# The opening of a two-layer-stack kernel: other order of loads and splits, filling products

## Chip, core and metric

The kernel runs on one core of a Trainium2 chip. The metric is the device time of one execution in microseconds (us), less is better. Before the change three runs gave 2031.55, 2033.75 and 2034.03 us, a median of 2033.75 us.

## What is computed

One launch computes a stack of transformer-like blocks on 256 tokens of width 1024, all in float32. The first block conditions its input on a vector `c` (and the context on `c_ctx`):

```
mod  = silu(c)     @ w_mod + b_mod        # 9 rows of 1024: shift, scale, gate for three sub-layers
modc = silu(c_ctx) @ w_mod + b_mod
ada_in(x, mod, j, g) = rmsnorm(x, g) * (1 + scale_j) + shift_j
xc = xc + 0.5 * gate * rmsnorm(swiglu(ada_in(xc, modc, 0, ...), w_in, w_out))   # context, first
x  = x  + 0.5 * gate * rmsnorm(swiglu(ada_in(x,  mod,  0, ...), w_in, w_out))   # then the latent
... mLSTM and pooling mixer, a second swiglu, then two layers of a second block (swiglu, mixer, swiglu)
```

The change touches only the first microseconds: the shift and scale of the context's first `ada_in`, and the first products of its swiglu with `ffn_w_in` (gate and up columns).

## The kernel before

Five engines run their own instruction streams and meet at semaphores. TensorE (PE) does all products. Weights come from HBM as units of 1 MB, loaded by SyncE (class `Sync`, line 724) into a ring of four raw buffers; the order of the units is the order in which `Tables.walk` lists them, and unit n waits until the buffer of unit n-4 has been read. A weight unit for a product has two **subtiles** of 128 x 1024 elements. Each subtile is split in two parts of lower precision whose sum is the weight: ScalarE (ACT) copies it rounded to `whi` (line 1533, `Scalar.fill`), VectorE (DVE) subtracts to `wlo` (line 2133, `Vector.fill`). Inputs are split in the same way (`cTh` and `cTl` for the context). `Tensor.sub_w` (line 968) does one subtile: it waits for `wlo` of it, and for each of 4 column groups and 2 row chunks issues three products of 256 columns, whi·high, whi·low, wlo·high: 24 products, recorded on line 910 (the helper `mm`).

Ahead of it stands the modulation. A modulation block is 512 columns of `w_mod`, loaded as two units (the first and second 512 rows). PE multiplies each unit unsplit with silu(c): four products with 32 stationary columns and 512 moving columns, each into its own 32 rows of a bank (`Tensor.mod`, line 1027; the profile shows 8 matmuls, two for each in float32). DVE adds the bias (`modr`, line 2277, `Vector.mod`), PE turns the row into columns (`settle`, line 1044, the rows `bank<-selm,modr`), DVE makes `modc` (shift) or `gcol` (scale) of it.

The text names four modulation blocks B1 to B4 in the order of `MODS` and their two units B1a, B1b and so on. B1 and B2 are shift and scale of the first half of the 1024 columns of the input, B3 and B4 those of the second half. Weight units are W1 to W4 in the order of `OPENING`: W1 (column group 0) and W2 (group 1) need the first half of the input, W3 and W4 the second half. Their subtiles are S1 to S8, two in each unit.

The order before, by queue:

- Loads: B1a B1b B2a B2b W1 B3a B3b B4a B4b W2 W3 W4 (`Tables.opening`, from line 305). B4b, four after W1, waits for both `wlo` splits of W1.
- PE (`Tensor.first_block`, line 1131): B1, B2, transposes of the normalised context with `settle` of B1 and B2 between, B3, S1, B4 with `settle` of B3, S2, `settle` of B4, then S3 to S8.
- ACT (line 1767): silu, sums of squares, normalised context `zc`; then for each half of the input: two `whi` splits, the wait for shift and scale, the scaling of one token tile (`full`, line 1604) and the rounding of both (`cTh`, line 1587). `stream` then goes on with the splits of S5 and later.
- DVE (line 2475): for each half: `modr`, two `wlo` splits, `gcol`, the scaling of the other token tile (line 2246), `cTl` (line 2201); the semaphore `xt_done` counts these.

From S1 on nothing else stands between PE and the rest of the kernel: every later phase follows in PE's program order.

Of the kernel before, what the change touches and what calls it, by code (L numbers as in the profile page):

```python
# [15 lines left out]
NRAW, NSPL = 4, 23  # L16
# [60 lines left out]
MODS = (0, 2, 1, 3, 6, 7, 8, 9, 4, 5, 12, 13, 10, 11, 14, 15, 16, 17)  # L77
EARLY, MIDDLE = 10, 14
PARTS = (10, 11, 12, 13, 16, 17)
OPENING = ((0, 0), (1, 0), (0, 1), (1, 1))  # L80
# [9 lines left out]
class Tables:  # L90
# [96 lines left out]
    def mod(self, nb, bank=None):  # L187
        self.take("mod", nb, bank=bank)
        self.mod_units[nb] = len(self.units)
        for kh in range(2):  # L190
            self.mod_read[len(self.units)] = (nb, kh, len(self.mod_units))
            self.unit([(slice(0, 2048), 4, self.I["w_mod"][kh * 512:kh * 512 + 512, nb * 512:nb * 512 + 512].rearrange("(k p) n -> p k n", p=128))], 0, 0)
        self.settle()
        self.open = nb
# [13 lines left out]
    def settle(self, bank=None):  # L208
        if self.open is not None:
            for s in range(mod_banks(self.open)):  # L210
                self.take("mod2", self.open, s, bank=bank)
            self.open = None
# [91 lines left out]
    def opening(self, wg, wu):  # L304


        self.mod(MODS[0])
        self.mod(MODS[1])
        for i in (2, 3):
            self.take("sh0", i, 0)  # L310
        self.settle()
        for i in (2, 3):
            self.take("sh0", i, 1)
        for g, kh in OPENING:
            rows, c = slice(kh * 512, kh * 512 + 512), g * 256
            if not kh:
                self.first["up", "c", g] = 2 * g
            self.unit([(n, 4, w[rows, c:c + 256].rearrange("(k p) n -> p k n", p=128)) for n, w in enumerate((wg, wu))], 1024, 2)
            if g == kh == 0:
                self.mod(MODS[2], 0)  # L320
                self.settle(5)
                self.mod(MODS[3], 3)
                self.settle(0)
                for b, key in ((1, (0, 0)), (2, (0, 1)), (4, (1, 0)), (3, (1, 1))):
                    self.take("up", "c", *key, bank=b)
            for v in range(2):
                if kh and v:
                    b, n = self.bank["up", "c", g, 1]
                    self.spent.append((b, n + 1))
                else:  # L330
                    self.inner += 1
                    self.spent.append((None, self.inner))
# [551 lines left out]
class Tensor:  # L884
# [80 lines left out]
            if each:  # L965
                each()

    def sub_w(self, q, key, s, xT, ntok, nsub, kk, width):

        m = self.m  # L970
        hi, lo = xT
        nf, per = width // 128, 512 // ntok
        wh, wl = self.split(q)
        for f in range(nf):
            if s == 0 and f % per == 0:
                self.bank(*key, f // per)
            b = self.t.bank[(*key, f // per)][0]
            o = m.psum[b][:, (f % per) * ntok:(f % per + 1) * ntok]
            for k in range(kk):
                kc, c = s * kk + k, slice(k * width + f * 128, k * width + f * 128 + 128)  # L980
                fin = s == nsub - 1 and k == kk - 1
                self.mm(o, wh[:, c], hi[:, kc, 0:ntok], kc == 0 and f % per == 0, False)
                self.mm(o, wh[:, c], lo[:, kc, 0:ntok], False, False)
                ins = self.mm(o, wl[:, c], hi[:, kc, 0:ntok], False, fin)
                if fin and (f % per == per - 1 or f == nf - 1):
                    ins.then_inc(m.full[b], 1)
                elif k == kk - 1 and f == nf - 1:
                    ins.then_inc(m.wsub_spent, 1)

    def turned(self, key, half, src):  # L990
        bank, full = self.bank(*key, half)
        for c in range(4):
            k = 4 * half + c
            ins = self.e.transpose(bank[:, c * 128:c * 128 + 128], src[:, k * 128:k * 128 + 128], self.m.ident[:, :])  # L994
        ins.then_inc(full, 1)
# [29 lines left out]
            self.e.wait_ge(self.m.xt_done, self.ready[i] - (s == 0))  # L1025

    def mod(self):
        m, e = self.m, self.e
        n, nb = self.nmod, MODS[self.nmod]
        u0 = self.t.mod_units[nb]  # L1030
        if n == 0:
            e.wait_ge(m.c_silu, 1)
        bank, full = self.bank("mod", nb)
        for kh in range(2):
            e.wait_ge(m.raw_in[(u0 + kh) % NRAW], self.t.raw_value[u0 + kh])
            for k in range(4):
                ins = self.mm(bank[32 * k:32 * k + 32, :], m.sct[:, 4 * kh + k, :], m.raw[:, (u0 + kh) % NRAW, k * 512:k * 512 + 512],
                              kh == 0, kh == 1)
            ins.then_inc(full if kh else m.mod_half, 1)
            if kh == 0:  # L1040
                self.settle()
        self.nmod += 1

    def settle(self):

# [85 lines left out]
    def first_block(self):  # L1131
        m, e = self.m, self.e
        cT, xT = (m.cTh, m.cTl), (m.xTh, m.xTl)
        self.mod()
        self.mod()
        e.wait_ge(m.ld_ident, 16)
        for half in range(2):
            for i in range(2):
                e.wait_ge(m.normed, 2 * i + half + 1)
                self.turned(("sh0", 2 + i), half, m.zc[:, i, :])  # L1140
                self.settle()
        self.nn, self.nx = 4, 4
        self.mod()
        for n, (g, kh) in enumerate(OPENING):
            e.wait_ge(m.xt_done, 4 if kh else 2)
            for v in range(2):
                self.sub_w(2 * n + v, ("up", "c", g), 2 * kh + v, cT, 256, 4, 2, 512)
                if n == 0:
                    if v == 0:
                        self.mod()  # L1150
                    else:
                        self.settle()

        def ahead_c(g):
            if 4 <= g < EARLY:
                self.mod()
        self.hidden("c", cT, 2, ahead_c, lambda g: None, between={
            4: lambda: self.shape_z(("sh0", 0), 0), 7: lambda: self.shape_z(("sh0", 1), 1), 12: lambda: self.summed(10)})
        self.own(2, 0)
        self.own(2, 1)  # L1160
        self.hidden("x", xT, 0, lambda g: None, self.beside, 6, {(1, 2 * NG - 6 + 5): lambda: self.shape_z(("sh1", 0), 0)},
                    {12: lambda: self.summed(12)})
        self.latent()
        self.renewed(2)
        order = [(("wo1", half), 2 * kh + v, 2 * (1 - kh) + v) for kh in (1, 0) for half in range(2) for v in range(2)]
        self.product([("wo1", 0), ("wo1", 1)], xT, 2, 4, 2, 512, self.mixed, tail=6, order=order, hooks={
            (0, 3): lambda: self.heads("ml", m.Mh, 1), (0, 5): self.settle, (1, 7): lambda: self.shape_z(("sh", 1, 0), 0)})
        self.ffn(1, xT, lambda i: self.shape_z(("sh", 1, i), i), lambda: self.shape_x(("sh", 2, 0), 0), 6, 6, (5, 4))
# [325 lines left out]
class Scalar:  # L1494
# [272 lines left out]
    def first_block(self):  # L1767
        m, e = self.m, self.e
# [8 lines left out]
        for i in range(2):  # L1777
            self.n.rstd += 1
            e.wait_ge(m.rstd, self.n.rstd)
            for half in range(2):  # L1780
                c = slice(half * 512, half * 512 + 512)
                e.activation(m.zc[:, i, c], m.xc[:, i, c], ACT.Copy, scale=st[i][:, 3:4]).then_inc(m.normed, 1)
        for half in range(2):
            self.force(2 + 2 * half)
            self.modulated(half)
            self.modulated(2 + half)
            self.shift(("sh0", 2), half, 0, 1, m.cTh, 0)
            self.shifted(("sh0", 3), half, m.cTh, 1)
# [11 lines left out]
        for u in range(2 * NG):  # L1800
            self.force(self.used + 1)
            if u == NG - 1:
                for i in range(2):
                    bank, _ = self.filled("dn", "c", 0, 0, i)
# [297 lines left out]
class Vector:  # L2102
# [372 lines left out]
    def first_block(self):  # L2475
        m, e = self.m, self.e
# [7 lines left out]
        self.mod()  # L2484
        self.normalize()
        for half in range(2):
            if half:
                self.mod()
            self.mod()
            self.force(2 + 2 * half)  # L2490
            self.settle()
            self.evacuated("mod2", half, 0)
            self.evacuated("mod2", 2 + half, 0)
            self.shift(("sh0", 3), half, 0, 1)
            for i in range(2):
                self.shifted(m.cTl, m.cTh, i, (half,))
        self.stream(8, between={5: lambda: self.hide("c", 0)})
        self.hide("c", 1)
        for g in range(2, NG):
# [560 lines left out]
```

## Time and profile before

| | |
|---|---|
| median of three runs | 2033.75 us (2031.55 to 2034.03) |
| profiled execution, its own time | 2034.56 us |
| its span, first to last instruction | 2032.7 us |
| mean granted TensorE clock | 0.997 |
| PE busy | 1994.2 us, 98% of the span |
| DVE / ACT / POOL busy | 66% / 54% / 4% |
| HBM read | 390.04 MB, 192 GB/s over the span |

A row of a timeline gives start and duration in us, then engine, line, operation, output<-inputs and count, and in brackets the idle time of that engine just before and what ended it. The granted clock is a share of TensorE's full speed.

### The profile page before, as it was taken

Reading aid. Unit: us, or ns where it says so; the run is one execution under the profiler, and the core shown is the slowest. Engines: PE = TensorE matmul, PEld = TensorE weight load, DVE = VectorE, ACT = ScalarE, POOL = GpSimd, SP = SyncE. Lnnn points to the kernel's source line nnn. Section 1 sums busy time; section 2 is a strip of 40 time slices with the busy share of each in tenths; the row PEclk is TensorE's granted clock in tenths of the full one; section 3 lists DMA queues with packets and bytes.
Section 4 is the critical chain, followed back from the end, with each engine's and each line's share of the span. In section 5 each row is a group of like instructions: output and inputs, shape, how many; then the busy total and the mean of one; then the engine's idle time right before and its main releaser. Section 6 shows DMA issues by size and latency. Waiting matters only on the chain.

```text
span 2032.7 us, 27622 instructions
## 1 busy us (share of the span) xinstructions
PE 1994.2 (98%) x10892; PEld 1687.8 (83%) x10892; DVE 1351.2 (66%) x2199; ACT 1104.4 (54%) x1722; POOL 74.1 (4%) x151
## 2 busy tenths in 40 slices
PE   7999999999989999999999999999999999999998
PEld 5988899987768888888897788888888897788887
DVE  4457676666777556655598897655665587987652
ACT  4344466445565446554646766545654646666552
POOL 0000000001010000000100000000000100000000
PEclk9999999999999999999999999999999999999999
DMA  9797755674257746655533466555755534457551
GB/s 340 250 305 257 236 189 178 208 266 156 99 187 246 229 157 217 205 180 206 198 125 127 145 227 218 184 170 160 239 179 197 204 120 149 142 190 235 186 184 45
DMA packets 281906, 392.91 MB, mean 193 GB/s; under 512 B 9612, under 2 KB 175932, under 8 KB 281648
## 3 DMA queue, kind: packets, MB, share of 16 engines
q1 hardware_dynamic: 277616, 379.62, 56.8%
q0 software_dynamic: 3184, 9.02, 1.3%
q10 hardware_dynamic: 976, 2.49, 0.3%
q8 instruction: 87, 1.43, 0.3%
q14 instruction: 43, 0.35, 0.0%
HBM read 390.04 MB, written 1.05 MB: 192 GB/s over the span
## 4 chain that ended last, share of the span: by engine, by line
PE 83%; DVE 6%; issue 4%; ACT 3%; DMA 2%; POOL 1%; SPq 0%; DVEq 0%; POOLq 0%; ACTq 0%
PE bank L946 20%; PE bank L948 20%; PE bank L947 20%; PE bank L910 20%; DMA raw<-in_ffn_w_in 2%; DVE wlo L2133 1%; PE bank L1086 1%; DVE junk L2832 1%; ACT whi L1533 1%; PE bank L994 1%; DVE wlo L2138 1%; ACT whi L1538 0%; DVE tm L2989 0%; ACT full L1604 0%; ACT junk L1593 0%
## 5 line engine op out<-in xcount | busy, mean ns | idle before, releaser
L2133 DVE TENSOR_TENSOR wlo<-raw,whi 128x1024 fp32r<-128x1024 f32 x360 | 435.0, 1224 | 272.3 <-ACT whi L1533 270.2
L1533 ACT ACTIVATE whi<-raw 128x1024 fp32r<-128x1024 f32 x360 | 376.3, 1058 | 381.4 <-PE bank L948 223.6
L946 PE MATMUL bank<-whi,xTh 128*128 128x512 f32 (+1 forms) x1344 | 528.7, 393 | 6.0 <-issue 3.6
L948 PE MATMUL bank<-whi,xTl 128*128 128x512 f32 (+1 forms) x1344 | 520.7, 387 | 0.0
L947 PE MATMUL bank<-wlo,xTh 128*128 128x512 f32 (+1 forms) x1344 | 520.0, 387 | 0.0
L2138 DVE SCALAR_TENSOR_TENSOR wlo<-raw,cols,whi 128x512 fp32r<-128x512 f32 (+2 forms) x608 | 407.1, 722 | 149.9 <-ACT whi L1538 146.6
L1538 ACT ACTIVATE whi<-raw,cols 128x512 fp32r<-128x512 f32 (+2 forms) x608 | 385.6, 696 | 147.0 <-PE bank L948 110.1
L946 PEld LDWEIGHTS bank<-whi,xTh 128*128 128x128 f32 x1344 | 252.6, 188 | 59.7 <-issue 7.2
L948 PEld LDWEIGHTS bank<-whi,xTl 128*128 128x128 f32 x1344 | 252.4, 188 | 52.3
L947 PEld LDWEIGHTS bank<-wlo,xTh 128*128 128x128 f32 x1344 | 252.8, 188 | 49.0 <-issue 0.5
L910 PE MATMUL bank<-xTh,whi 128*128 128x256 f32 x696 | 197.9, 284 | 0.0
L910 PE MATMUL bank<-xTl,whi 128*128 128x256 f32 x696 | 196.9, 283 | 0.0
L910 PE MATMUL bank<-xTh,wlo 128*128 128x256 f32 x696 | 196.9, 283 | 0.0
L946 PE MATMUL bank<-whi,hThb 128*128 128x512 f32 x352 | 138.0, 392 | 0.0
L948 PE MATMUL bank<-whi,hTlb 128*128 128x512 f32 x352 | 137.1, 389 | 0.0
L947 PE MATMUL bank<-wlo,hThb 128*128 128x512 f32 x352 | 137.0, 389 | 0.0
L910 PEld LDWEIGHTS bank<-xTh,whi 128*128 128x128 f32 x696 | 133.5, 192 | 1.2 <-issue 1.0
L910 PEld LDWEIGHTS bank<-xTl,whi 128*128 128x128 f32 x696 | 133.5, 192 | 0.4 <-issue 0.2
L910 PEld LDWEIGHTS bank<-xTh,wlo 128*128 128x128 f32 x696 | 133.5, 192 | 0.0
L910 PE MATMUL bank<-cTh,whi 128*128 128x256 f32 x392 | 113.1, 288 | 0.7 <-DVE cTl L2201 0.7
L910 PE MATMUL bank<-cTh,wlo 128*128 128x256 f32 x392 | 111.6, 285 | 0.0
L910 PE MATMUL bank<-cTl,whi 128*128 128x256 f32 x392 | 111.5, 285 | 0.0
(375 smaller groups left out, 2447.6 us busy)
## 6 DMA issues: line engine op xcount, KB each, us to landing
raw<-in_w_in SPq DMA_DIRECT2D x68, 1024.0 KB, 5.2
raw<-in_ffn_w_in SPq DMA_DIRECT2D x132, 512.0 KB, 5.8
raw<-in_ffn_w_gate SPq DMA_DIRECT2D x88, 512.0 KB, 4.1
raw<-in_ffn_w_up SPq DMA_DIRECT2D x88, 512.0 KB, 5.1
raw<-in_ffn_w_down SPq DMA_DIRECT2D x40, 1024.0 KB, 5.0
raw<-in_w_mod SPq DMA_DIRECT2D x36, 1024.0 KB, 5.6
raw<-in_ffn_w_out SPq DMA_DIRECT2D x30, 1024.0 KB, 5.7
raw<-in_w_out SPq DMA_DIRECT2D x12, 1024.0 KB, 5.1
```

The source lines that it names most:

```text
L910: return self.e.matmul(o, lhsT, rhs, start=start, stop=stop, skip_group_check=True)
L946: e.matmul(o, hi[:, kc, sl], wh[:, c], start=at == 0 and k == 0, stop=False)
L947: e.matmul(o, hi[:, kc, sl], wl[:, c], start=False, stop=False)
L948: ins = e.matmul(o, lo[:, kc, sl], wh[:, c], start=False, stop=fin)
L994: ins = self.e.transpose(bank[:, c * 128:c * 128 + 128], src[:, k * 128:k * 128 + 128], self.m.ident[:, :])
L1086: ins = e.transpose(bank[:, (2 * c + i) * 128:(2 * c + i + 1) * 128], htok[:, 2 * (g % 2) + i, c * 128:c * 128 + 128], m.ident[:, :])
L1533: e.activation(wh, raw, ACT.Copy).then_inc(m.whi_done, 1)
L1538: ins = e.activation(wh[:, c], raw[:, c], ACT.Copy, scale=m.cols[:, a + k:a + k + 1])
L2133: e.tensor_tensor(wl, raw, wh.bitcast(F32), ALU.subtract).then_inc(m.wlo_done, 1)
L2138: ins = e.scalar_tensor_tensor(out=wl[:, c], in0=raw[:, c], scalar=m.cols[:, a + k:a + k + 1], in1=wh[:, c].bitcast(F32), op0=ALU.mult, op ...
L2832: ins = e.scalar_tensor_tensor(out=y[:, c, :], in0=m.uC[:, c, j:j + 256], scalar=w_, in1=y[:, c, :], op0=ALU.mult, op1=ALU.add)
```

## The change

Only the opening is reordered, and products with no use for the result are put into PE's stream.

- Loads: W2 now stands ahead of B4: B1 B2 W1 B3 W2 B4 W3 W4. The ring puts B4a behind the two `wlo` splits of W1, and W3 behind the reading of B3b.
- ACT: for the first half one `whi` split stands ahead of the scaling instead of two, for the second half three.
- DVE: for the first half the scaling and `cTl` stand ahead of the two `wlo` splits. For the second half: `modr` of B3, `wlo` of S3, `settle` of B3, `wlo` of S4, `modr` and `settle` of B4, scaling.
- PE: the halves of the modulation blocks are issued apart (`mod_rows`), and 28, 6, 6 and 10 filling products (`warm`: 32 stationary and 256 moving columns, operands `sct`, written to banks that are overwritten later) stand after B1a, after B1b, ahead of B2b and ahead of B3a. S1 goes in three passes (`first_sub`): all eight whi·high products, all eight whi·low, then B3b, then the eight wlo·high. S2 follows, then B4a, the first half of S3, B4b, the second half of S3, `settle` of B4, S4, and S5 to S8 after the wait for the second half of the input.

```diff
@@ Tables.opening
             if g == kh == 0:
                 self.mod(MODS[2], 0)
                 self.settle(5)
-                self.mod(MODS[3], 3)
-                self.settle(0)
+            if g == 1 and kh == 0:
+                self.mod(MODS[3], 0)
+                self.settle(5)
...
@@ Tensor
+    def first_sub(self, cT):
...
+        e.wait_ge(m.whi_done, 1)
+        e.wait_ge(m.pair_hi, 2)
+        products(wh, cT[0], 0)
+        e.wait_ge(m.xt_done, 2)
+        products(wh, cT[1], 1)
+        self.mod_rows(MODS[2], 1).then_inc(m.full[self.t.bank["mod", MODS[2]][0]], 1)
+        self.nmod = 3
+        self.split(0)
+        products(wl, cT[0], 2).then_inc(m.wsub_spent, 1)
...
+        def warm(b, n):
+            for k in range(n):
+                self.mm(m.psum[b][32 * (k % 4):32 * (k % 4) + 32, 0:256], m.sct[:, k % 8, :], m.sct[:, :, :].rearrange("p k s -> p (k s)"), True, True)
...
+        self.mod_rows(MODS[0], 0).then_inc(m.mod_half, 1)
+        warm(idle, 28)
+        self.mod_rows(MODS[0], 1).then_inc(m.full[mods[0]], 1)
+        self.nmod = 1
+        warm(idle, 6)
+        self.mod_rows(MODS[1], 0).then_inc(m.mod_half, 1)
+        self.settle()
+        e.wait_ge(m.ld_ident, 16)
+        turned(0, 0)
+        warm(idle, 6)
+        self.mod_rows(MODS[1], 1).then_inc(m.full[mods[1]], 1)
...
+        self.evacuated("mod2", MODS[0], 0)
+        warm(self.t.bank["mod2", MODS[0], 0][0], 10)
+        self.bank("mod", MODS[2])
+        self.mod_rows(MODS[2], 0).then_inc(m.mod_half, 1)
+        self.first_sub(cT)
+        self.settle()
+        self.sub_w(1, ("up", "c", 0), 1, cT, 256, 4, 2, 512)
+        self.bank("mod", MODS[3])
+        self.mod_rows(MODS[3], 0).then_inc(m.mod_half, 1)
...
+        self.sub_w(2, ("up", "c", 1), 0, cT, 256, 4, 2, 512, mid=last_rows)
+        self.settle()
+        self.sub_w(3, ("up", "c", 1), 1, cT, 256, 4, 2, 512)
+        e.wait_ge(m.xt_done, 4)
@@ Scalar.first_block
         for half in range(2):
-            self.force(2 + 2 * half)
+            self.force(1 + 3 * half)
             self.modulated(half)
@@ Vector.first_block
         for half in range(2):
+            self.mod()
             if half:
+                self.force(3)
+                self.settle()
+                self.force(4)
                 self.mod()
-            self.mod()
-            self.force(2 + 2 * half)
             self.settle()
...
             for i in range(2):
                 self.shifted(m.cTl, m.cTh, i, (half,))
+            self.force(2)
```

## Rows read from the trace of the kernel before

**Rows 1.** The page's first part: engine, busy us (share), instructions.
```profile
PE 1994.2 (98%) x10892; PEld 1687.8 (83%) x10892; DVE 1351.2 (66%) x2199; ACT 1104.4 (54%) x1722; POOL 74.1 (4%) x151
```

**Rows 2.** The chain that ended last, 20 to 46 us: start, us, what.
```profile
26.97 1.31 DVE cTl L2201 x2
...
28.32 17.68 PE bank L910 x131
```

**Rows 3.** Windows: PE, PEld, DVE, ACT, POOL busy, PEclk, DMA share, GB/s.
```profile
30.00:32.00 2.00, 2.00 (x11) 2.00 (x11) 0.00 (x0) 0.00 (x0) 0.00 (x0) 0.50 1.06 371
```

**Rows 4.** Timeline of PE in the opening: start, us, what, idle before.
```profile
12.66 1.94 PE L910 MATMUL bank<-raw,sct 128*32 128x512 f32 x8 [3.84 <-DMA raw<-in_w_mod]
...
15.26 1.93 PE L910 MATMUL bank<-raw,sct 128*32 128x512 f32 x8 [0.66 <-DMA raw<-in_w_mod]
...
18.92 1.93 PE L910 MATMUL bank<-raw,sct 128*32 128x512 f32 x8
...
21.73 1.12 PE L910 MATMUL bank<-selm,modr 128*128 128x2 f32 x8
...
24.15 1.07 PE L910 MATMUL bank<-raw,sct 128*32 128x512 f32 x8
...
26.57 1.06 PE L910 MATMUL bank<-raw,sct 128*32 128x512 f32 x8 [1.36 <-DMA raw<-in_w_mod]
...
31.61 0.41 PE L910 MATMUL bank<-cTl,whi 128*128 128x256 f32 x1
...
31.82 0.41 PE L910 MATMUL bank<-cTh,wlo 128*128 128x256 f32 x1
...
32.55 0.28 PE L910 MATMUL bank<-cTl,whi 128*128 128x256 f32 x1
...
32.67 0.28 PE L910 MATMUL bank<-cTh,wlo 128*128 128x256 f32 x1
...
38.83 0.95 PE L910 MATMUL bank<-selm,modr 128*128 128x2 f32 x8
...
45.48 0.28 PE L910 MATMUL bank<-cTh,whi 128*128 128x256 f32 x1
```

**Rows 5.** Timeline of ACT in the opening.
```profile
21.10 2.00 ACT L1533 ACTIVATE whi<-raw 128x1024 fp32r<-128x1024 f32 x2 [2.04 <-DMA raw<-in_ffn_w_in]
...
24.77 1.50 ACT L1604 ACTIVATE full<-bank,modc,gcol 128x128 f32<-128x128 f32 x4 [1.67 <-issue]
...
36.09 2.01 ACT L1533 ACTIVATE whi<-raw 128x1024 fp32r<-128x1024 f32 x2 [8.63 <-DMA raw<-in_ffn_w_in]
...
40.13 1.51 ACT L1604 ACTIVATE full<-bank,modc,gcol 128x128 f32<-128x128 f32 x4 [2.03 <-issue]
...
42.73 4.01 ACT L1533 ACTIVATE whi<-raw 128x1024 fp32r<-128x1024 f32 x4
```

**Rows 6.** Timeline of DVE in the opening.
```profile
20.99 0.69 DVE L2277 TENSOR_TENSOR modr<-bank,brow 128x512 f32<-128x512 f32 x1 [3.30 <-PE bank L910]
...
22.19 2.36 DVE L2133 TENSOR_TENSOR wlo<-raw,whi 128x1024 fp32r<-128x1024 f32 x2 [0.37 <-ACT whi L1533]
...
24.46 0.22 DVE L2341 SCALAR_TENSOR_TENSOR gcol<-bank,cols 128x4 f32<-128x4 f32 x2
...
43.81 4.63 DVE L2133 TENSOR_TENSOR wlo<-raw,whi 128x1024 fp32r<-128x1024 f32 x4 [0.18 <-ACT whi L1533]
```

**Rows 7.** Timeline of SyncE's DMA issues: start, us, what.
```profile
24.57 0.37 SPq L724 DMA_DIRECT2D raw<-in_w_mod  x1
...
53.78 0.37 SPq L724 DMA_DIRECT2D raw<-in_w_mod  x1
```

**Rows 8.** DMA issues in those two moments: KB each, us to landing.
```profile
raw<-in_w_mod SPq DMA_DIRECT2D x1, 1024.0 KB, 7.5
...
raw<-in_w_mod SPq DMA_DIRECT2D x1, 1024.0 KB, 5.1
```

**Rows 9.** Waits of SyncE's queue, 10 to 60 us: total, times, longest.
```profile
SPq L724 <- DVE wlo L2133: 21.2, 6, 5.6
```

More of the change, by code:

```diff
@@ L966, in product_w, with products, sub_w @@
                 each()
-    def sub_w(self, q, key, s, xT, ntok, nsub, kk, width):
+    def first_sub(self, cT):
+        m, e, key = self.m, self.e, ("up", "c", 0)
+        wh, wl = (w[self.t.slot[0]] for w in (m.wh, m.wl))
+        banks = [self.bank(*key, i)[0] for i in range(2)]
+        def products(w, x, n):
+            for f in range(4):
+                o = banks[f // 2][:, f % 2 * 256:f % 2 * 256 + 256]
+                for k in range(2):
+                    ins = self.mm(o, w[:, k * 512 + f * 128:k * 512 + f * 128 + 128], x[:, k, 0:256], n == k == f % 2 == 0, False)
+            return ins
+        e.wait_ge(m.whi_done, 1)
[7 more added lines that the diff above has]
+        products(wl, cT[0], 2).then_inc(m.wsub_spent, 1)
+    def sub_w(self, q, key, s, xT, ntok, nsub, kk, width, mid=None):
         m = self.m
@@ L988, in sub_w @@
                     ins.then_inc(m.wsub_spent, 1)
+            if mid and f == 1:
+                mid()
     def turned(self, key, half, src):
@@ L1027, in mod @@
     def mod(self):
[L1028 to L1032, printed above, removed]
+        m, nb = self.m, MODS[self.nmod]
         bank, full = self.bank("mod", nb)
         for kh in range(2):
[L1035 to L1039, printed above, removed]
+            self.mod_rows(nb, kh).then_inc(full if kh else m.mod_half, 1)
             if kh == 0:
@@ L1042, in mod, with mod_rows @@
         self.nmod += 1
+    def mod_rows(self, nb, kh):
+        m, u = self.m, self.t.mod_units[nb] + kh
+        bank = m.psum[self.t.bank["mod", nb][0]]
+        self.e.wait_ge(m.raw_in[u % NRAW], self.t.raw_value[u])
+        for k in range(4):
+            ins = self.mm(bank[32 * k:32 * k + 32, :], m.sct[:, 4 * kh + k, :], m.raw[:, u % NRAW, k * 512:k * 512 + 512], kh == 0, kh == 1)
+        return ins
     def settle(self):
@@ L1133, in first_block @@
         cT, xT = (m.cTh, m.cTl), (m.xTh, m.xTl)
-        self.mod()
-        self.mod()
-        e.wait_ge(m.ld_ident, 16)
[L1137 to L1141, printed above, removed]
-        self.nn, self.nx = 4, 4
-        self.mod()
-        for n, (g, kh) in enumerate(OPENING):
-            e.wait_ge(m.xt_done, 4 if kh else 2)
-            for v in range(2):
[L1147 to L1152, printed above, removed]
+        mods = [self.t.bank["mod", nb][0] for nb in MODS[:4]]
@@ new lines, in warm, with turned @@
+        def warm(b, n):
+            for k in range(n):
+                self.mm(m.psum[b][32 * (k % 4):32 * (k % 4) + 32, 0:256], m.sct[:, k % 8, :], m.sct[:, :, :].rearrange("p k s -> p (k s)"), True, True)
+        def turned(i, half):
+            e.wait_ge(m.normed, 2 * i + half + 1)
+            self.turned(("sh0", 2 + i), half, m.zc[:, i, :])
+        idle = self.t.bank["sh0", 3, 1][0]
+        e.wait_ge(m.c_silu, 1)
+        self.mod_rows(MODS[0], 0).then_inc(m.mod_half, 1)
+        warm(idle, 28)
@@ new lines, in first_block @@
+        self.mod_rows(MODS[0], 1).then_inc(m.full[mods[0]], 1)
[3 more added lines that the diff above has]
+        self.settle()
+        e.wait_ge(m.ld_ident, 16)
+        turned(0, 0)
+        warm(idle, 6)
+        self.mod_rows(MODS[1], 1).then_inc(m.full[mods[1]], 1)
+        self.nmod = 2
+        turned(1, 0)
+        self.settle()
+        turned(0, 1)
+        turned(1, 1)
+        self.nn, self.nx = 4, 4
+        self.evacuated("mod2", MODS[0], 0)
@@ new lines, in first_block, with last_rows @@
+        warm(self.t.bank["mod2", MODS[0], 0][0], 10)
[6 more added lines that the diff above has]
+        self.mod_rows(MODS[3], 0).then_inc(m.mod_half, 1)
+        def last_rows():
+            self.mod_rows(MODS[3], 1).then_inc(m.full[mods[3]], 1)
+            self.nmod = 4
+        self.sub_w(2, ("up", "c", 1), 0, cT, 256, 4, 2, 512, mid=last_rows)
@@ L1154, in ahead_c @@
+        self.settle()
+        self.sub_w(3, ("up", "c", 1), 1, cT, 256, 4, 2, 512)
+        e.wait_ge(m.xt_done, 4)
+        for n, (g, kh) in enumerate(OPENING[2:]):
+            for v in range(2):
+                self.sub_w(4 + 2 * n + v, ("up", "c", g), 2 + v, cT, 256, 4, 2, 512)
         def ahead_c(g):
@@ L2486, in first_block @@
         for half in range(2):
+            self.mod()
             if half:
+                self.force(3)
+                self.settle()
+                self.force(4)
                 self.mod()
-            self.mod()
-            self.force(2 + 2 * half)
             self.settle()
```

## The prediction

> **What bounds the kernel now.** I read the engine shares first: PE is busy 1994.2 of 2032.7 us, so it sets the time wherever it has work [rows 1]. Then the chain of waits over the opening: before 28.3 us it runs through ACT and DVE (scaling, then `cTl`), and from 28.32 us it is PE alone [rows 2]; the windows of the opening show PE full and, from 30 to 32 us, its granted clock at 0.50, the lower of its two levels (1.2 GHz), while the loads move 371 GB/s [rows 3]. From S1 on every instruction of PE follows in one program order, and the ring of loads is paced by PE and the splits. So a change here is worth what it moves the moment from which PE has no more gaps. I take the start of S5 as that mark: 45.48 us before [rows 4], since S5 to S8 and all behind them are the same instructions in the same order. The profiled execution took 2034.56 us (span 2032.7, so 1.86 around it); the runs' median is 2033.75, 0.81 lower. I work the difference out in the profiled execution and apply it to the median.
>
> **What PE could save.** PE starts S1 at 28.32 [rows 2] and S5 at 45.48, 17.16 us later. Its own work in between is 4 subtiles of 24 products at 0.12 us (32.55 to 32.67) = 11.5, two halves of B4 at about 1.05 and two `settle` at about 0.95 = 4.0, together 15.5; the rest is the low clock: 15 products (28.83 to 32.03; two of them stand in the rows, 31.61 and 31.82) at 0.21 us instead of 0.12, so 1.4 us [rows 4]. In the new order that work begins earlier and part of S1 fills the wait for B3b.
>
> **Filling products.** A half block is four products with 512 moving columns and takes 1.93 us at the low level (12.66 us) and 1.06 at the high one (26.57); four fillers with 256 columns are half of that, 0.5 to 0.97 us [rows 4]. The 28 are seven such groups, 3.5 to 6.8 us, in a hole that ends at 12.66 and lasted 3.84 us, so from 8.82 [rows 4]. So they end between 12.3 and 15.6. Before, PE worked without a gap from 15.26, and its settle at 21.73 took 1.12 us, already the high level [rows 4]; in the new order the unbroken work begins with B1a, so the level should rise while the fillers run. I take an end between the two, 14.3, 1.6 us late for B1b, and the high level from there. The six after it then cost 0.75, B2a ends at 17.0 instead of 17.2, settle and the first transposes go in about 1.4, the next six in 0.75, and B2b ends near 20.2 instead of 18.92 + 1.93 = 20.85 [rows 4]. If all is fast from early on it is 19.3. I take 20.2; both ends are kept. The last ten fillers cost 1.25 us and end near 24.1, where B3a is due anyway (24.15).
>
> **Scaling ahead of the splits.** Before, B2's `modr` ran at 20.99, its settle at 21.73, but DVE then did two `wlo` (22.19, 2.36 us) and reached `gcol` only at 24.46; ACT's scaling began at 24.77 [rows 4 to 6]. New: `modr` 20.25 to 20.95, settle to 21.9, `gcol` 22.0, scaling at about 22.4. Its other bound is ACT's one remaining `whi`, which waits for W1 (21.10) and takes 1.0, so 22.1 [rows 5]. Scaling thus begins between 22.1 and 22.4, 2.4 to 2.6 earlier. From there the same chain: both `cTh` 2.6 later (40.13 to 42.73 in the second half), both `cTl` 3.5 later (24.77 to 28.28) [rows 2, 5]: 25.0 and 25.9.
>
> **S1 in three passes.** B3a ends near 25.1. Passes one and two are 16 products, 1.9 us, to 27.0; B3b's data were there at 26.57 [rows 4], so B3b takes 27.0 to 28.0. Pass three (1.0) ends at 29.0, settle of B3 at 29.9, S2 at 32.8. The first `wlo` runs 25.8 to 27.0 and hides under passes one and two; without that cover pass three would wait for it. No gap so far, and the clock should stay high. Up to here PE is about 5.8 us ahead with S2 (38.7 before: 24 products ahead of the 38.83 settle).
>
> **W2 ahead of B4, and the wait that moves.** This is where it is given back. The load of B4a, like that of B4b before, waits for both `wlo` of W1: SyncE's queue spends 21.2 us in six waits on `wlo` in this stretch [rows 9]. Before, those splits were done at 24.55 and the load went out at 24.57; it landed 7.5 us later, at 32.1, behind loads already queued [rows 6 to 8]. Now both `wlo` stand behind `cTl`: they end at 25.8 + 2.4 = 28.2, and B4a goes out then. W2 is the last load queued ahead of it; it lands about 3 us behind B3b (1.05 MB at 371 GB/s [rows 3] is 2.8), so near 29.6, and B4a meets empty queues. A block load into nearly empty queues took 5.1 us (issue at 53.78), a loaded one 7.5 [rows 7, 8]. I take 5.1, as the queue has run dry by then: B4a at 33.2, B4b 2.75 later (the spacing of 26.57 and 32.1, two loads), near 36.0. Queued behind B4a on SyncE are B4b, W3 and W4: W3 lands about 39 and W4 about 42, ahead of their splits (below).
>
> The Trainium skill ("DMA: Bandwidth & Descriptors", Anatomy of one DMA) has the issuing sequencer hold a transfer until its semaphore is met, and a fixed cost of about 2.0 us plus bytes over 436 GB/s, measured on the other issue path. That is an estimate of 4.4 us for a block; the trace's 5.1 is nearer to this queue and is used. By the page's figure the mark would come 0.7 us earlier.
>
> PE then: B4a 33.2 to 34.2 (0.4 us idle), half of S3 (12 products, 1.44) to 35.7, B4b 36.0 to 37.0, the other half to 38.5, settle of B4 to 39.4. S4 ends at 42.3. Meanwhile the second half must be scaled: settle at 38.83 + 0.95 led to scaling at 40.13, so 0.35 later [rows 4, 5]: 39.8. ACT then has scaling and both roundings (2.6) and only then the `whi` of S5, and DVE its `wlo`, which began 3.68 us after the scaling (43.81) and takes 1.2 [rows 5, 6]: S5 can begin at 39.8 + 3.7 + 1.2 + 0.05 = 44.75, with the fillers' 0.2 either way, and PE stands idle from 42.3. Before, the same chain was ready at 45.05, just ahead of PE.
>
> **The sum.** S5 at 44.85 instead of 45.48: 0.6 us gained. PE's work alone would have given 3.9 (S5 at 41.6 without the waits of 0.4, 0.3 and 2.5); 3.2 of it turn into waits for B4. 2034.56 - 0.6 = 2034.0 for a profiled execution, 2033.75 - 0.6 = 2033.1 for the median. Unknown to both sides: each us by which B4b lands earlier or later moves the mark by one, until PE's own work (3.9 gained) is the end on the one side, and the loaded 7.5 us, 2.4 later, on the other. Off the mark nothing is added: the bias rows, banks and later loads are released at the same steps or earlier.
>
> **Rivals.**
> *The clock falls in the new gap.* PE idles some 2.5 us ahead of S5. Before, B3's two half blocks with 1.36 us of idle time between them, and idle time again ahead of S1, were followed by the low level over most of S1 [rows 3, 4], at a price of 1.4 us. For it: the gap is longer than that one. Against it: the gap lies between dense subtiles. Time: 2033.1 + 1.4 = 2034.5. The skill's "TensorE: Matmul & The Clock Gate" (Loop structure matters more than you think) says that a long wait for a load between matmuls sends the clock back to half; the trace shows that level from 30 to 32 us, behind waits for B3.
> *B4 lands late (the slower side).* It decides from B4b at 36.6 on, where the gain is gone. If SyncE's release at 28.2 is followed by the loaded 7.5 us, B4b lands near 38.4, S5 begins at 47.2, and the median is 2033.75 + 1.7 = 2035.5; with the clock's fall 2036.9. For it: the load leaves 3.6 us later than before by construction. Against it: hardly anything is queued in front.
> *No wait for B4.* If B4 lands by 34 or the scaling chain is shorter than its rows, S5 follows S4: up to 3.9 us gained, 2029.9; half of it 2031.5. Against it: `wlo` of W1 can't end before 27.9 even with the scaling at 22.1.
> *The fillers don't raise the clock.* With the low level up to 21.5 as before, the 28 end at 15.6, B2b near 25, scaling at 27, `cTl` at 30.5, B4b near 40.7, S5 near 49.6: 4.1 us slower, 2037.9. Against it: PE had the high level by 21.73 with less work behind it.
>
> **How the numbers follow.** Forecast 0.45 (own range 2032.0 to 2034.2), clock 0.23, late B4 0.13, no wait 0.15, fillers 0.04. About 0.2% (4.1 us) is what a measurement of this kernel can tell from no change: below 2029.7 or above 2037.8. Only the far end of "no wait" touches the first, only the fillers, or late B4 with the clock and more, the second: faster 0.07, same 0.88, slower 0.05. The range 2030.4 to 2035.9 leaves out the far half of "no wait", the fillers and late B4 with the clock.
>
> **What would show it.** In the changed profile: `gcol` of B2 ahead of the first `wlo`, scaling at 22 to 22.5; S1's first product near 25 at 0.12 us spacing; B4a's issue right behind the second `wlo`, near 28, landing 5 us later; PE idle ahead of B4a and for 2 to 3 us ahead of S5, ended by `wlo`. Wrong, if S5 follows S4 without a gap, if B4b's half block starts before 35 or after 37, or if the low clock shows past 25 us.

## The result: 0.27% slower, and the profile after

The changed kernel took 2039.03 us (median of 12 runs, 2035.45 to 2041.22), the kernel before beside it 2032.8 (12 runs): ratio 1.0027 [1.0019, 1.0034], 5.5 us by the ratio (the two medians are 6.2 apart). The forecast was 2033.1 us and no difference; the time lies above the range. One run of all that follow, 2207 us at a granted clock of 0.85 (14 tiny products added), is left out of the ratios. The profiled execution of the changed kernel took 2039.41 us, its span is 2037.6.

Its first page part and the rows of instruction fetches in the third part (queue, kind: packets, MB, share of 16 engines):

```profile
PE 1998.5 (98%) x10992; PEld 1691.0 (83%) x10992; DVE 1351.3 (66%) x2199; ACT 1104.0 (54%) x1722; POOL 74.2 (4%) x151
...
q8 instruction: 87, 1.43, 0.3%
```

PE has 100 matmuls and 100 weight loads more than in [rows 1]: the 50 fillers. 87 packets of 16 KB (1.43 MB / 87) for the 21,984 records of PE is one for about 250 of them. The case turns on that row, and the prediction did not read it. (Line 910 of the kernel before is line 911 of the changed one.)

The chain that ended last in the changed opening (start, us, what), in place of [rows 2]:

```profile
21.37 0.99 ACT whi L1589
...
22.41 1.51 ACT full L1660 x4
...
24.61 1.29 DVE cTl L2257 x2
25.90 2.28 DVE wlo L2189 x2
...
28.20 0.37 SPq L725
...
28.61 8.66 DMA raw<-in_w_mod
...
37.31 3.49 PE bank L911 x28
...
41.14 1.52 ACT full L1660 x4
...
44.81 1.24 DVE wlo L2189
...
46.18 3.89 PE bank L911 x18
```

This is the chain that was forecast, link by link: scaling, `cTl`, both `wlo` of W1, the issue of B4, its landing, scaling of the second half, `wlo` of S5, S5. Only one link has another length: the 8.66 us end with B4b at 37.27, where 36.0 was forecast. PE's timeline beside [rows 4] (start, us, what, idle before):

```profile
9.02 4.83 PE L911 MATMUL bank<-sct 128*32 128x256 f32 x56
13.66 1.05 PE L911 MATMUL bank<-raw,sct 128*32 128x512 f32 x8
...
25.04 1.06 PE L911 MATMUL bank<-raw,sct 128*32 128x512 f32 x8 [0.63 <-DMA raw<-in_w_mod]
...
37.31 1.06 PE L911 MATMUL bank<-raw,sct 128*32 128x512 f32 x8 [0.56 <-DMA raw<-in_w_mod]
...
46.18 0.35 PE L911 MATMUL bank<-cTh,whi 128*128 128x256 f32 x1 [2.42 <-DVE wlo L2189]
```

The 28 fillers end at 13.7, B3a starts at 25.0, S5 at 46.18 behind 2.42 us without work. The windows from there (columns as in [rows 3]):

```profile
44.00:46.00 2.00, 0.00 (x0) 0.00 (x0) 1.83 (x4) 2.00 (x3) 0.00 (x0) 1.00 1.10 348
46.00:48.00 2.00, 1.82 (x9) 1.85 (x10) 2.00 (x3) 1.62 (x2) 0.00 (x0) 0.61 0.75 238
48.00:50.00 2.00, 2.00 (x12) 2.00 (x11) 1.44 (x2) 0.00 (x0) 0.00 (x0) 0.54 0.73 209
```

PE is idle from 44 to 46, then the granted clock is 0.61 and 0.54: behind the gap PE ran at its lower level (1.2 GHz) for a while, which cost 1.55 us (+0.70 to +2.25 in the table below). The low stretch of before at 30 us [rows 3] is not there.

To see where the rest went, I compare the start of the same PE instruction in both traces, counted back from the last one (after minus before, us):

| place (time in the trace before) | S5, 45.5 | 57 | 120 | 200 | 560 | 610 | 640 | end |
|---|---|---|---|---|---|---|---|---|
| changed kernel | +0.70 | +2.25 | +2.88 | +3.61 | +1.66 | +1.66 | +4.84 | +4.94 |

So S5 comes 0.7 us later, not 0.6 earlier; the clock makes it 2.25; and far behind the edited code it goes on: +0.65 at 113 us, +0.9 at 152, +1.55 at 622, where PE waits. Of the changed kernel's waits from 52 to 156 us this is the only row, of those from 610 to 645 the same (engine, line, waited for: us, times, longest; `htoka` is a tile that DVE writes behind a split):

```profile
PE bank L911 <- DVE wlo L2189: 1.5, 2, 0.9
...
PE bank L947 <- DVE htoka L2418: 1.9, 1, 1.9
```

In the trace before there is no row for the first stretch, and the one for the second reads:

```profile
PE bank L946 <- DVE htoka L2362: 0.3, 1, 0.3
```

The step of -1.95 between 200 and 560 us is for the most part a low clock at 540.7 (1.67 us) that the trace before has and this one has not; of the 14 traces of this document 11 have it between 538 and 546 us. The +1.6 right behind 622 is a low clock at 626.7 that no other trace has. The waits come again in the second trace of this kernel (below).

### The profile page after: what moved, and what is told of

It reads as the page before. It is cut to its first block, busy times and chain, and to the rows that moved or that the text cites. A ratio compares the mean times of both kernels' runs of the same rounds, so it can differ in the third digit from the quotient of the medians.

```text
span 2037.6 us, 27822 instructions
## 1 busy us (share of the span) xinstructions
PE 1998.5 (98%) x10992; PEld 1691.0 (83%) x10992; DVE 1351.3 (66%) x2199; ACT 1104.0 (54%) x1722; POOL 74.2 (4%) x151
## 3 DMA queue, kind: packets, MB, share of 16 engines
q8 instruction: 87, 1.43, 0.3%
HBM read 390.04 MB, written 1.05 MB: 192 GB/s over the span
## 4 chain that ended last, share of the span: by engine, by line
PE 82%; DVE 6%; issue 4%; DMA 4%; ACT 3%; POOL 1%; SPq 0%; DVEq 0%; POOLq 0%; ACTq 0%
PE bank L947 20%; PE bank L949 20%; PE bank L948 20%; PE bank L911 19%; DMA raw<-in_ffn_w_in 2%; DVE wlo L2189 1%; PE bank L1112 1%; DVE junk L2891 1%; ACT whi L1589 1%; PE bank L1020 1%; DMA raw<-in_w_mod 1%; DVE wlo L2194 1%; ACT whi L1594 0%; DVE tm L3048 0%; ACT full L1660 0%
```

## What the waits hang on: fetches of PE's instructions

The loads behind those waits took longer. In the chains that lead to 622 us, the load that starts at 612.0 took 6.87 us, and the same one in the kernel before 5.31 (start, us, what; changed, then before):

```profile
612.00 6.87 DMA raw<-in_ffn_w_in
```

```profile
610.36 5.31 DMA raw<-in_ffn_w_in
```

The transfers of the changed kernel and of the one before from 19 to 25 us, while W1 and B3 land (queue, kind: packets, MB, share of 16 engines):

```profile
q1 hardware_dynamic: 1339, 2.24, 104.8%
q8 instruction: 1, 0.02, 1.2%
```

```profile
q1 hardware_dynamic: 1332, 2.27, 106.0%
q0 software_dynamic: 32, 0.00, 0.5%
```

The changed kernel has an instruction packet in this stretch, the one before has none. Such a packet takes 1.06 us (median of 87). It comes each time PE has used up some 250 instructions, so more instructions ahead of everything move all fetches behind them. The traces show this directly: counted in PE's records, less the added ones, the fetches from the second on fall on the same place as before (2 records off in the median, at most 41) in the five traces with none or 256 added. In those with 64, 128 or 200 the median is 52 to 108 records. Packets start at 32.1, 46.2, 59.9, 75.6, 93.5, 109.8, 122.9, 138.2 us in the trace before and at 20.2, 34.2, 51.9, 66.4, 81.3, 98.0, 113.0, 127.2, 146.2 in the one after; later at 607.8 before, 615.5 after. The one at 34.2 stands between B4a (33.43) and B4b (37.27): 3.84 us apart, where the forecast took 2.75. From 80 to 150 us PE follows close behind the loads, which the kernel before issues in groups from 95.6, 109.9, 124.3 and 138.8 us; it has its fetches 0.1 to 2.1 us ahead of these four.

Two loads can be compared over many traces. The load of 612 us is the best: in the nine traces without a fetch between its issue and its landing it takes 4.97 to 5.31 us, in the five with one 5.88 to 6.87. Those five are the four traces with just the 50 fillers and the one of the kernel before with 50 tiny products. The other is B4: in the kernels that load it behind W2, its halves land 2.64 to 2.76 us apart in the three traces without a fetch that starts between the issue of B4a and the landing of B4b, and 3.67 to 3.97 in the five with one. Why a packet of about 1 us costs a load that much is not shown; that the load has to wait for the DMA engine that is busy with the packet would fit. A second queue of this kind on the page (q14, 43 packets) has none beside the waits of 113 and 150 us nor beside the load of 612 us.

## The experiments

The first four ask about the opening: the changed kernel once more, and three that alter a part of it. The others ask about the fetches.

**The changed kernel again.**

> The changed kernel unaltered, for a second trace. Theory A (the change itself costs the time in the opening, the rest is how loads happen to land): S5 begins again near 46.1 us and the low clock follows it, but PE's later waits for splits (0.6 us at 113.5, 0.9 at 152, 1.9 at 625.6 in the first trace of the change) move by half a us or more. Theory B (the new order of loads disturbs the ring for good): all three waits come back at the same places within 0.3 us. Time in both: 4 to 7 us above the kernel before.

2038.54 us, ratio 1.0028 [1.0018, 1.0038]. S5 comes 1.8 us late (W1 lands at 22.45), no low clock follows, though the gap ahead of S5 is 2.42 us again; then +0.5 at 113, +0.4 at 148, +1.4 at 622. So the time repeats, the low clock behind the gap does not, and the later waits do: two of the three come back within theory B's 0.3 us, the one near 150 at about half its size, as theory A had it.

**The gap ahead of S5 filled** with 20 more fillers:

```
         e.wait_ge(m.xt_done, 4)  # just ahead of it:
+        warm(mods[3], 20)
```

> The changed kernel with 20 more filling products between S4 and the wait for the second half of the input, in the gap ahead of S5. If the gap makes the clock fall: S5 still begins near 46.1 us, its products stand 0.12 us apart instead of 0.21, S6 begins about 1.5 us earlier than in the changed kernel, and the time falls by 1 to 1.5 us. If the fall has another cause, or the load-paced stretch from 82 to 150 us takes the gain back: no difference beyond 0.5 us at 152 us.

2038.78 us, 1.0027 [1.0016, 1.0037]. S5 starts at 47.2 where 46.1 was expected (W1 lands at 22.29). There is no low clock at S5 and no gain: in place of the wait at 622 there are others, 2.6 us in three up to 156 us and 0.8 at 533. With 280 instructions added its fetches stand at still other places.

**B4 ahead of W2 again**, with both halves and `settle` of B4 ahead of S3:

```
-            if g == 1 and kh == 0:
                 self.mod(MODS[3], 0)
...
-        self.sub_w(2, ("up", "c", 1), 0, cT, 256, 4, 2, 512, mid=last_rows)
+        self.mod_rows(MODS[3], 1).then_inc(m.full[mods[3]], 1)
         self.settle()
+        self.sub_w(2, ("up", "c", 1), 0, cT, 256, 4, 2, 512)
```

> The changed kernel with the load order of before (B4 ahead of W2), B4 and its settle ahead of S3 on PE and DVE; scaling first, three passes and fillers stay. If the whole load stream sets S5 (ten units have to land, whichever is last): B4b lands near 33.5 us, W2 near 37, the gap moves ahead of S3, and S5 begins at 45.3 to 46.5, the time within 1.5 us of the changed kernel. If the place of B4 behind W2 is what costs: S5 at 45 or earlier and 1.5 us or more gained on the changed kernel.

2040.12 us, 1.0033 [1.0023, 1.0044]. PE's waits move ahead of S3 (timeline):

```profile
36.92 1.05 PE L910 MATMUL bank<-selm,modr 128*128 128x2 f32 x8 [0.92 <-DVE modr L2331]
39.93 0.58 PE L910 MATMUL bank<-cTh,whi 128*128 128x256 f32 x1 [1.96 <-DVE wlo L2187]
```

W2 now comes last and S3's split with it; the clock is low around that gap (from 38.8), S5 is 2.8 us late (48.3, where 45.3 to 46.5 was expected), and 1.5 at 622 comes on top. So the old load order gains nothing back, and the later waits do not hang on the new one.

**W1's splits ahead of the first scaling**, on ACT and DVE as before:

```
-            self.force(1 + 3 * half)
+            self.force(2 + 2 * half)
...
+            else:
+                self.force(2)
```

> The changed kernel with the two splits of W1 back ahead of the first scaling (on ACT and on DVE); load order, three passes and fillers stay. If the release of W1's buffer sets when B4 lands and B4 sets S5: B4a is issued near 25 us instead of 28.2, B4b lands near 36 instead of 37.3, and S5 begins about 1.2 us earlier (44.9), although S1 begins 2.3 us later. If the start of S1 sets the rest: S5 begins 1 to 2 us later than in the changed kernel.

2041.23 us, 1.0036 [1.0023, 1.0048]: PE then stands 2.79 us for `cTh` ahead of S1 (low clock at 29.6) and again ahead of S5, 4.3 us late:

```profile
28.77 1.33 PE L911 MATMUL bank<-cTh,whi 128*128 128x256 f32 x8 [2.79 <-ACT cTh L1643]
...
49.79 0.36 PE L911 MATMUL bank<-cTh,whi 128*128 128x256 f32 x1 [2.41 <-DVE wlo L2189]
```

The issue and landing of B4 came as expected (25.74, and B4b at 35.86), but S5 is later than either theory had it, 1 to 2 us. Scaling ahead of the splits is worth 2.5 us at S5 against the second trace of the changed kernel (47.27, W1 as late as here) and 3.6 against the first (46.18). All four traces with just the 50 fillers lose 1.1 to 1.55 us at 622, whatever the opening.

**Instructions without the change.** Tiny products (32 stationary, 2 moving columns, into a bank that is overwritten later) in PE's idle time ahead of B1a and between its halves, in the kernel before:

```
+        def pad(n):
+            for k in range(n):
+                self.mm(m.psum[idle][32 * (k % 4):32 * (k % 4) + 32, 0:2], m.sct[:, k % 8, :], m.sct[:, 0, 0:2], True, True)
+        e.wait_ge(m.c_silu, 1)
+        pad(16)
+        self.mod(lambda: pad(34))
```

> The kernel before, with nothing changed but 50 tiny products (32 stationary and 2 moving columns, into a bank that is overwritten later) in PE's idle time ahead of B1a and between its halves: 200 more PE instructions, as many as the changed kernel's fillers bring. Theory, instruction fetch: every 256th PE instruction a 16 KB fetch holds one DMA engine for about 1.1 us, and the 200 extra instructions move all fetches to the places they have in the changed kernel (near 20 us, then near 615 to 617 us). So PE should wait about 0.5 to 1.5 us more near 113, near 150 and near 622 us, and the time should be 2 to 4 us above that of the kernel before, without any change of the opening's order. Rival, the opening's order costs: no later wait, same time as before within 1 us.

> The kernel before with 64 tiny products in the same two places: 256 more PE instructions, so one more fetch near 10 to 20 us and all later fetches at the same instructions of the body as before. Theory, instruction fetch: no wait at 113, 150 and 622 us, and the time of the kernel before within 1 us, although more was added than with 50. Rival, added PE instructions cost by themselves: slower than with 50.

> The kernel before with 16 tiny products (64 more PE instructions). Theory, instruction fetch: fetches near 90, 107, 119, 135 and 148 us, late in the trains of loads, and near 600 and 629 us, so off the load of 612 us: 0 to 3 us above the kernel before, with waits in the stretch from 100 to 150 us and none at 622 us. Rival, added instructions cost by their number: within 0.5 us of the kernel before.

> The kernel before with 32 tiny products (128 more PE instructions, half the distance of two fetches). Theory, instruction fetch: the loads of the stretch from 80 to 150 us go out in trains near 81, 95, 110, 124.5 and 139 us, and the kernel before has its fetches just ahead of four of them (93.5, 109.8, 122.9, 138.2); with 128 instructions more they should come near 86, 103, 115, 131 and 144 us, inside the trains, and the time should be 1 to 4 us above the kernel before, though less was added than with 64. Rival, added instructions cost by their number: below 50's +3 us and near 64's +0.5.

| added products (instructions) | ratio to before | us above before | S5 | 120 | 200 | 610 | 640 |
|---|---|---|---|---|---|---|---|
| 16 (64) | 1.0013 [1.0005, 1.0022] | 2.6 | -0.47 | +0.51 | +1.49 | +2.17 | +1.94 |
| 32 (128) | 1.0005 [0.9996, 1.0014] | 1.0 | -0.08 | +0.86 | +1.56 | +1.37 | +1.14 |
| 50 (200) | 1.0015 [1.0006, 1.0024] | 3.1 | -0.36 | +0.50 | +1.14 | -0.78 | -0.17 |
| 64 (256) | 1.0002 [0.9993, 1.0011] | 0.4 | -0.20 | -0.20 | -0.46 | -0.55 | -0.78 |

(From S5 on: shift of the profiled execution as in the table above; the profiled run with 50 was the second fastest of its 11 and has no low clock at 540.) The time does not go with the number added: 16 cost 2.6 us, 64 nothing that can be told (0.4). With 50, the waits of the changed kernel are there without any change of the order: at 111 and 150 us (timeline of PE below), and at 622 us a smaller one, 0.9 us where the changed kernel has 1.9 and the kernel before 0.3. Together they add 2.2 us in this trace.

```profile
111.16 0.38 PE L910 MATMUL bank<-cTh,whi 128*128 128x256 f32 x1 [0.78 <-DVE wlo L2143]
...
149.59 0.39 PE L910 MATMUL bank<-cTh,whi 128*128 128x256 f32 x1 [0.86 <-DVE wlo L2143]
```

With 64 PE has none in these places. In the transfers from 94 to 100 us the kernel with 50 has an instruction packet and the one with 64 has none (first with 50, then with 64):

```profile
q1 hardware_dynamic: 1082, 1.63, 88.5%
q8 instruction: 1, 0.02, 1.2%
...
raw<-in_ffn_w_in SPq DMA_DIRECT2D x2, 512.0 KB, 9.9
```

```profile
q1 hardware_dynamic: 1144, 1.69, 86.8%
...
raw<-in_ffn_w_in SPq DMA_DIRECT2D x2, 512.0 KB, 8.4
```

The fetch at 95.6 stands right behind the issue at 95.24, and the loads behind it take 9.9 us in place of 8.4; with 64 it came at 93.2, ahead of the group. W1 shows the same. Its split on ACT starts when it has landed (timeline of ACT; with 50, 64, then 16):

```profile
22.25 2.00 ACT L1543 ACTIVATE whi<-raw 128x1024 fp32r<-128x1024 f32 x2 [3.12 <-DMA raw<-in_ffn_w_in]
```

```profile
22.41 2.00 ACT L1543 ACTIVATE whi<-raw 128x1024 fp32r<-128x1024 f32 x2 [2.99 <-DMA raw<-in_ffn_w_in]
```

```profile
21.23 2.00 ACT L1543 ACTIVATE whi<-raw 128x1024 fp32r<-128x1024 f32 x2 [2.06 <-DMA raw<-in_ffn_w_in]
```

With 50 and 64 a fetch comes at 13.0 and W1's split is 1.15 and 1.3 us later than in [rows 5]; with 16 the first fetch comes at 30.5, and W1 is on time. The run with 32 stands at the low end of what was expected: 1.2 us in the trace, 1.0 [-0.8, 2.9] in the runs, where 1 to 4 were named, so by the runs it is not told from no change. The one with 16 has no wait at 622, but a longer one for the loaded tile `pm` at 533 (1.5 us in place of 0.8).

**The changed kernel with the fetches moved back**: 14 tiny products behind its first 28 fillers, so 256 instructions over before.

```
         warm(idle, 28)
+        for k in range(14):
+            self.mm(m.psum[idle][...], m.sct[:, k % 8, :], m.sct[:, 0, 0:2], True, True)
```

> The changed kernel with 14 tiny products behind its first 28 fillers: 256 extra PE instructions over the kernel before instead of 200, so the later fetches fall on the same instructions as before. Theory, instruction fetch: the later waits (about +0.5 at 113, +0.4 at 148, +1.5 at 622 us) are gone, and the time is 2 to 3 us below the changed kernel's, near 2036; the opening stays as it is, S5 at 45 to 47.5 us. Rival, the opening's order makes the later waits: same as the changed kernel, near 2038.5.

2035.58 us, 1.0011 [1.0002, 1.0020] where the changed kernel has 1.0027: 3.3 us less, by adding work. PE has no wait at 113, 150 or 622; in the trace S5 is at +0.38 (45.86), the end at -0.40.

**The same with 22 fillers in the first group and 20 ahead of S5** (64 in all), run twice:

> The changed kernel with 22 fillers instead of 28 in the first group and 20 more ahead of S5: 64 fillers in all, 256 extra PE instructions, so the later fetches fall on the same instructions as before, and PE is not idle ahead of S5. Theory, instruction fetch with the clock: no later waits and no low clock behind S5, 2034 to 2036, lowest of the kernels with the new order. Rival, the opening's order makes the later waits: near 2038.5 as the run with the gap filled.

> The kernel of the run gap_phase, unaltered, for a second trace of it. There PE waited 2.7 us at 134 us and 1.5 us more at 148 us though its fetches stand where those of phase_back do against the loads (0.24 us behind the issue of the train at 110 to 111.5 us, as in the kernel before); the loads of that train took 8.0 and 9.3 us in place of 6.1 and 7.1. Theory, instruction fetch with a disturbance of the loads by chance: this trace shows no such wait, S5 at 46.5 to 47.5 us, about +1.5 us over the kernel before from there to the end. Rival, 22 fillers and the filled gap make that wait: it is there again, 2 to 4 us at 134 to 148 us.

2036.57 and 2036.81 us, both 1.0011 [1.0002, 1.0020]: above the 2034 to 2036 that was expected, and no gain over the 14 tiny products. In the first trace PE waits 2.67 us ahead of 138.2 (134 in the time of before) and then has the low clock, about 1.6 us more; the second has neither, but a wait near 150 (timeline of PE, first and second trace):

```profile
138.24 0.38 PE L911 MATMUL bank<-cTh,whi 128*128 128x256 f32 x1 [2.67 <-DVE wlo L2190]
```

```profile
151.64 0.39 PE L911 MATMUL bank<-cTh,whi 128*128 128x256 f32 x1 [1.42 <-DVE wlo L2190]
```

The first one goes back to a load issued at 111.49, 7.1 us to landing in place of 5.3 in the second trace. The expectation had the fetches of this kernel at the same place against the loads as before; that was misread: they come 0.24 and 0.15 us behind that issue here, 0.1 ahead of it before and 1.4 ahead in the run with 14 products. Since the second trace has the fetch in the same place and no such delay, the fetch alone does not explain the 2.67 us, and what does is open. The wait near 150 in the second trace goes with a fetch: at 141.7 it stands inside the group issued from 140.6. S5 is 1.5 to 1.7 us late in this kernel, and 256 instructions set the place against the loads only roughly.

**The changed kernel without its fillers**: `warm` issues nothing.

> The changed kernel without its 50 filling products: the new order of loads, splits and products alone, with as many PE instructions as the kernel before. Theory, instruction fetch: the first fetch comes near 30 us again, W1 lands near 21.1 instead of 22.4 us, and no wait of 0.4 to 1.5 us is added at 113, 150 and 622 us; what is left is the opening itself, S5 at 46 to 49.6 us because the clock stays low longer (the forecast's rival had 49.6), so 0.5 to 4 us above the kernel before. Rival, the new order makes the later waits: they stay, and the time is above the changed kernel's 2038.5.

2037.28 us, 1.0014 [1.0005, 1.0023]. W1 lands at 21.16, nothing is added at 113 and 622. Against the expectation there is +0.8 at 148: a fetch at 142.3 comes ahead of the landing (143.9) of a unit that took 6.1 us in place of 5.3. The fetch is at the same instruction as before, but the loads around it have moved, so the same count does not by itself restore the place. S5 starts at 47.75, and the low clock follows (48.6), +3.8 us at 57. So the fillers give the opening 1.6 us against the first trace of the changed kernel (S5 at 46.18), 0.5 against the second (47.27), and took more than that far behind it.

None of these kernels beats the one before: the best of them adds 64 tiny products and takes the same time, 1.0002 [0.9993, 1.0011].

## Why the prediction was wrong

**"Off the mark nothing is added."** This is the step that failed, with "every instruction of PE follows in one program order" and the whole difference read at S5. The order holds, but behind S5 PE follows the loads closely (80 to 150 us, 622 us), and the 200 instructions of the fillers moved the fetches into those loads. In the first trace this is 0.65 + 0.9 + 1.55 = 3.1 us; in the runs it is 1.0015 for 50 products alone (3.1 us), and 1.0027 to 1.0011 for taking it back (3.3 us of the 5.5). The prediction priced the fillers by PE's time alone and put what they do to the instruction fetches at nothing.

**B4b's landing.** Forecast 36.0, measured 37.27. B4a was right: issue at 28.20 (28.2), landing 33.43 after 5.2 us (33.2). The term that was too small is the 2.75 us between the halves, which were 3.84 with the fetch at 34.2 between them, again the fillers' doing; without a fetch there they are 2.64 to 2.76, as forecast. "Each us by which B4b lands later moves the mark by one" held: 44.85 + 1.27 = 46.12, measured 46.18. So the rival "B4 lands late" came true (its point was 36.6), by another cause than the loaded queue it named. In the second trace W1 is late as well (22.45, fetch at 20.0), B4a is issued at 29.21, and S5 begins at 47.27. B4b's half block starts at 37.31 and the low clock shows at 46.4: two of the prediction's own signs of being wrong.

**The clock in the gap.** The rival named +1.4 us and the gap ahead of S5. Behind gaps of 2.41 to 2.42 us the low clock came in three traces, at about 1.55 us each (the first trace, the kernel without fillers, W1's splits first), and did not come in two (the second trace, 14 products more). The Trainium skill ("TensorE: Matmul & The Clock Gate", Loop structure matters more than you think) says that a long wait for a load between matmuls sends the clock back to half. These gaps are waits for a split, and behind them it fell in three of five traces; what decides was not shown.

**Right.** The fillers do raise the clock: they end at 13.7 (14.3 forecast), and B1b behind them takes 1.05 us in place of 1.94. Scaling begins at 22.41 (22.1 to 22.4), both `wlo` end at 28.2 as forecast, and what PE gains is given back to waits for B4, 0.56 us ahead of B4b (0.3 forecast) and 2.42 ahead of S5 (2.5). Two sums of the prediction are off in themselves without changing the outcome: its chain to S5 adds up to 44.75 and the sum takes 44.85, and 15.5 and 1.4 us make 16.9 of the 17.16 that it splits up.

**Open.** With the fetches back, 2.2 us [0.4, 4.1] remain in the runs, though the one trace of that kernel ends 0.4 us ahead. S5 lies at +0.4 to +1.8 in the three traces of the two kernels with this opening, so part of it is the opening. Each of the three has a fetch beside W1, B3a or B4, so what the opening gives without one was not seen. Whether low clocks or disturbed loads carry the rest was not shown.

## What to carry over

Instructions added to PE can cost more than their time: here they moved all its later instruction fetches, and where PE follows its loads closely a fetch beside a load became a wait. Read the instruction queue of the page's DMA part, see where its packets stand against the loads that PE waits for, and test a gain or loss of 0.1 to 0.3% with a kernel that has the same number of instructions, with a look at where its fetches fall. A difference behind the edited part can be a finding: compare the two traces instruction by instruction to the end, and a second trace tells what comes back (the waits) from what does not (the low clock at 626.7).

## What the runs showed of the hardware

One packet of 16 KB comes on the instruction queue for about 250 matmul and weight-load records of PE and takes 1.06 us (0.88 to 2.0). Beside loads that fill the 16 DMA engines (share 1.0 to 1.1 in the windows) it delays a unit of 1 MB by 1.0 to 1.4 us (W1 lands at 21.1 to 21.2 us in the three traces without a fetch between 13 and 30 us, at 22.2 to 22.5 in the nine with one from 13.0 to 20.0; in two the fetch comes at 20.2 and 20.5, W1 is there at 21.3, and B3a behind it is 1.1 late). Sixteen products of two columns, placed where PE is idle, made a kernel of 2034 us 2.6 us slower [1.0, 4.5].
